# Retention products of scores and tokens for two heads at a time, in seven block products in place of eight

**Profile.** How to read it: one execution, slowest core, us unless ns; L and a number is a source line. 1 busy time by engine, 2 the same in 40 slices (tenths; PEclk the granted TensorE clock), 3 DMA queues, 4 the chain that set the end, 5 groups by cost and what they waited for, 6 DMA issues and landing times.

```text
span 974.0 us, 13261 instructions; the slowest of 8 cores (967.2 to 974.0 us)
## 1 busy us (share of the span) xinstructions
PE 956.5 (98%) x5393; PEld 920.3 (94%) x5393; DVE 569.2 (58%) x798; ACT 479.4 (49%) x686; POOL 0.9 (0%) x8
## 2 busy tenths in 40 slices
PE   8999999999999999999999999999999999999897
PEld 8999999999999999999999999999999998778685
DVE  4975554654545555462578455654332457888786
ACT  5865443454424454342464445544221434879775
POOL 0000000000000000000000000000000000000000
PEclk8999999999999999999999999999999999999999
DMA  8534333244332354351440345446442357079995
GB/s 266 187 92 131 105 108 109 66 128 127 92 108 66 109 156 127 104 170 51 130 131 1 130 151 149 137 139 202 122 123 82 108 145 231 8 239 327 327 317 187
DMA packets 37932, 138.46 MB, mean 142 GB/s; under 512 B 4720, under 2 KB 5104, under 8 KB 37360
## 3 DMA queue, kind: packets, MB, share of 16 engines
q1 hardware_dynamic: 37584, 137.06, 45.7%
q10 hardware_dynamic: 288, 0.55, 0.3%
HBM read 137.07 MB, written 0.52 MB: 141 GB/s over the span
## 4 chain that ended last, share of the span: by engine, by line
PE 86%; DVE 5%; DMA 4%; ACT 3%; issue 0%; SPq 0%; DVEq 0%; ACTq 0%
PE bank L718 28%; PE bank L720 27%; PE bank L719 27%; DMA w_late<-in_w_units 2%; DMA w_raw<-in_w_units 1%; DVE w_cut_lo L1437 1%; ACT h_rest_hi L1184 1%; PE bank L1078 1%; DMA y<-in_x_win 1%; PE bank L743 1%; ACT s_t L1342 0%; PE bank L819 0%; PE bank L820 0%; DVE pT_lo L1437 0%; DVE w_cut_behind_lo L1437 0%
## 5 line engine op out<-in xcount | busy, mean ns | idle before, releaser
L1437 DVE TENSOR_TENSOR w_cut_lo<-w_raw,w_cut_hi 128x1024 fp32r<-128x1024 f32 x127 | 154.8, 1224 | 99.1 <-ACT w_cut_hi L1172 99.0
L1172 ACT ACTIVATE w_cut_hi<-w_raw 128x1024 fp32r<-128x1024 f32 x127 | 132.6, 1050 | 51.4 <-PE bank L720 42.2
L718 PE MATMUL bank<-h_win_hi,w_cut_hi 128*128 128x384 f32 x224 | 75.9, 339 | 0.0
L719 PE MATMUL bank<-h_win_lo,w_cut_hi 128*128 128x384 f32 x224 | 75.5, 337 | 0.0
L720 PE MATMUL bank<-h_win_hi,w_cut_lo 128*128 128x384 f32 x224 | 75.4, 337 | 0.0
L718 PE MATMUL bank<-aT_hi,w_cut_hi 128*128 128x384 f32 x216 | 73.0, 338 | 0.0
L719 PE MATMUL bank<-aT_lo,w_cut_hi 128*128 128x384 f32 x216 | 72.9, 337 | 0.0
L720 PE MATMUL bank<-aT_hi,w_cut_lo 128*128 128x384 f32 x216 | 72.9, 337 | 0.0
L718 PE MATMUL bank<-hT_hi,w_cut_hi 128*128 128x384 f32 x180 | 60.9, 338 | 0.4 <-DVE hT_lo L1438 0.4
L720 PE MATMUL bank<-hT_hi,w_cut_lo 128*128 128x384 f32 x180 | 60.5, 336 | 0.0
L719 PE MATMUL bank<-hT_lo,w_cut_hi 128*128 128x384 f32 x180 | 60.5, 336 | 0.0
(11 more groups left out here) (366 smaller groups left out, 2635.6 us busy)
## 6 DMA issues: line engine op xcount, KB each, us to landing
w_raw<-in_w_units SPq DMA_DIRECT2D x167, 512.0 KB, 3.9
w_late<-in_w_units SPq DMA_DIRECT2D x45, 512.0 KB, 10.5
w_raw<-in_x_units SPq DMA_DIRECT2D x32, 512.0 KB, 3.9
x_rest_in<-in_x_rest SPq DMA_DIRECT2D x2, 1280.0 KB, 16.4
dist<-in_dist SPq DMA_DIRECT2D x1, 1536.0 KB, 23.0
x_res<-in_x_win SPq DMA_DIRECT2D x1, 1536.0 KB, 11.2
y<-in_x_win SPq DMA_DIRECT2D x3, 384.0 KB, 9.9
q_scale<-in_q_scale SPq DMA_DIRECT2D x1, 512.0 KB, 10.5
```

The lines of the kernel that those rows point to most:

```text
L718: pe.matmul(dst, stat[0], mov[0], start=first, stop=False)
L719: pe.matmul(dst, stat[0], mov[1], start=False, stop=False)
L1172: act.activation(unit(u, slice(None))[0], raw(u), ACT.Copy, scale=1.0 if scale is None else scale) \
L1437: return dve.tensor_tensor(dst, src, hi.bitcast(f32), ALU.subtract)
```

**Timings so far.**

| | before |
|---|---|
| median of the timed runs | 973.84 us |
| profiled execution, its time | 975.74 us |
| profiled execution, span of the slowest core | 974.0 us |
| spans of the 8 cores | 967.2 to 974.0 us |
| TensorE matmul busy | 956.5 us (98%), 5,393 recorded |
| VectorE busy | 569.2 us (58%) |
| ScalarE busy | 479.4 us (49%) |
| GpSimd busy | 0.9 us, 8 instructions |
| DMA | 138.46 MB, mean 142 GB/s |
| chain that ended last | TensorE 86%, VectorE 5%, DMA 4%, ScalarE 3% |

**Computes.**

```python
# layer 0, 4 heads, dk 256, dv 512, sequence 1024, d_model 1024
q, k, v, g = split(rms_norm(x) @ w_in)
fwd = sum over s <= t of gamma_f^(t-s) (q_t . k_s) v_s
bwd = sum over s >  t of gamma_b^(s-t) (q_t . k_s) v_s
o = fwd + bwd
o = o * rsqrt(mean(o * o) + EPS)                 # for each head
h = (silu(g) * o) @ w_out
# then residual, MLP (1024 -> 4096 -> 1024), layer 1: windowed attention and MLP
```

**Patch.** Two heads a and b become a pair. Their score matrices stand side by side as a 1024x768 operand, in four blocks (512 tokens x 384), and the tokens in four blocks of 512x512. Strassen's method (in Winograd's form of the sums) multiplies the blocks in seven steps in place of eight. Each step is four jobs "X" of 12 matmuls. New beside them:

- "T": six subtractions of score blocks for each pair, on VectorE (four of 128x768, two of 128x1536)
- "B": the hi and lo parts of one block (128x1536) for each step, two buffers in turn
- the left sums: SyncE loads the token blocks once more, GpSimd forms four combinations in two halves (eight operations of 128x1024), and SyncE stores them to DRAM, from where they come back as units. The loads of later units wait until all are stored; so do "T" and "B" of the first pair.
- partial results are added in fp32 by VectorE in SBUF ("X" in steps 1, 3, 4, 5, 6) or copied by ScalarE (steps 0, 2); three steps continue in the PSUM bank of an earlier one, and "AX" rounds the sums for the value projection
- keys, queries and scores of both heads come ahead of the seven steps; the masks' arguments ("MK") move from the old jobs "X" to the keys and gates, the exponentials ("ME") with them.

```diff
+LEFT = {0: (0, 0), 2: (0, 1), 6: (1, 1)}
+LEFT_SUMS = (1, 3, 4, 5)
+GOES_ON = {2: 0, 5: 3, 6: 4}
...
+    for pair in range(PAIRS):
+        a, b = 2 * pair, 2 * pair + 1
+        if pair:
+            gate(a, 0)
+        head_scores(a)
+        for u in range(2):
+            keys(b, u)
+        for u in range(2):
+            query(b, u)
+        for dt in range(1, 4) if pair else (3,):
+            gate(a, dt)
+        head_scores(b)
+        for step in range(STEPS):
+            for c in range(4):
+                job(("X", pair, step, c), ("X", pair, step, c // 2))
+        head_values(a)
+        gate(b, 0)
+        job(("R", "col", a))
+        gate(b, 1)
+        job(("R", "row", a))
+        gate(b, 2)
+        head_outputs(a)
+        if pair + 1 < PAIRS:
+            gate(b, 3)
+            head_values(b)
+            query(b + 1, 0)
+            job(("R", "col", b))
+            query(b + 1, 1)
+            job(("R", "row", b))
+            keys(b + 1, 0)
+            head_outputs(b)
...
+def beside():
+
+    ops = {}
+    for pair in range(PAIRS):
+        a, b = 2 * pair, 2 * pair + 1
+        for u in range(2):
+            for piece, some in enumerate(((0, 1), (2,), (3,))):
+                ops["K", b, u, piece] = [("MK", b, 4 * u + j) for j in some]
+        ops["Q", b, 1] = [("ME", b), ("B", pair, 0)]
+        for i in range(4):
+            ops["S", b, 2 * i + 1] = [("T", pair, i)]
+        ops["S", b, KT - 1] += [("B", pair, 1)]
+        ops["X", pair, 0, 1] = [("T", pair, 4)]
+        ops["X", pair, 1, 1] = [("T", pair, 5)]
+        for step in range(2, STEPS):
+            ops["X", pair, step - 2, 3] = [("B", pair, step)]
+        for c in range(4):
+            ops["X", pair, STEPS - 1, c] = [("AX", a, 2 * c), ("AX", a, 2 * c + 1)]
+        for k in range(KT):
+            ops["O", a, k] = [("AX", b, k)]
+        if pair + 1 < PAIRS:
+            for dt in range(4):
+                ops["G", b, dt] = [("MK", b + 1, 2 * dt), ("MK", b + 1, 2 * dt + 1)]
+            ops["R", "row", b] = [("ME", b + 1)]
+    return ops
...
+    elif name[0] == "X" and name[2] in GOES_ON:
+        m = JOB["X", name[1], GOES_ON[name[2]], name[3]]
+        BANK[n], BEFORE[n] = BANK[m], [m]
+        users[BANK[n]], since[BANK[n]] = [n], n
...
+            def left_combinations():
+
+                sp.wait_ge(x_summed, 3)
+                for t in range(2):
+                    if t:
+                        sp.wait_ge(left_stored, 16 * 4)
+                    for i, block in enumerate(((0, 0), (0, 1), (1, 0), (1, 1))):
+                        sp.dma_start(left[i][:, :], x_units[left_unit(block, t)]).then_inc(left_loaded, 16)
+                    for i, (buf, step) in enumerate(((4, 4), (2, 3), (0, 1), (1, 5))):
+                        sp.wait_ge(left_made, 4 * t + i + 1)
+                        sp.dma_start(left_sums[LEFT_SUMS.index(step), t], left[buf][:, :]).then_inc(left_stored, 16)
+                sp.wait_ge(left_stored, 16 * 8)
...
+            for t in range(2):
+                pool.wait_ge(left_loaded, 16 * 4 * (t + 1))
+                pool.tensor_tensor(left[4][:, :], left[0][:, :], left[2][:, :], ALU.subtract).then_inc(left_made, 1)
+                pool.wait_ge(left_made, 4 * t + 1)
+                pool.tensor_tensor(left[2][:, :], left[2][:, :], left[3][:, :], ALU.add).then_inc(left_made, 1)
+                pool.wait_ge(left_made, 4 * t + 2)
+                pool.tensor_tensor(left[0][:, :], left[2][:, :], left[0][:, :], ALU.subtract).then_inc(left_made, 1)
+                pool.wait_ge(left_made, 4 * t + 3)
+                pool.tensor_tensor(left[1][:, :], left[1][:, :], left[0][:, :], ALU.subtract).then_inc(left_made, 1)
...
-            def mix_tokens(n, h, c):
+            def mix_tokens(n, pair, step, c):
                 u = READS[n][0]
                 start(n)
                 unit_ready(u)
                 if c == 0:
-                    pe.wait_ge(s_ready, KT * h + KT)
-                for j in range(KT):
-                    mm = mm3(bank(n)[:, 0:WIN], unit(u, part(j)), cut(aT, j), j == 0, j == KT - 1)
+                    pe.wait_ge(b_ready, STEPS * pair + step + 1)
+                dst, b_part = bank(n)[:, 0:WIN], b_pairs[pair][step % 2]
+                for s in range(4):
+                    stat, mov = unit(u, part(2 * s + c % 2)), cut(b_part, s)
+                    pe.matmul(dst, stat[0], mov[0], start=s == 0 and step not in GOES_ON, stop=False, skip_group_check=True)
+                    pe.matmul(dst, stat[0], mov[1], start=False, stop=False, skip_group_check=True)
+                    mm = pe.matmul(dst, stat[1], mov[0], start=False, stop=s == 3, skip_group_check=True)
                 mm.then_inc(job_done, 1)
...
+            def round_part(_, pair, step):
+
+                if step == 0:
+                    read_out(act, JOB["S", 2 * pair, KT - 1])
+                    if pair:
+                        job_ended(act, JOB["K", 2 * pair + 1, 1, 2])
+                    else:
+                        act.wait_ge(left_stored, 16 * 8)
+                elif step == 5:
+                    read_out(act, JOB["S", 2 * pair + 1, KT - 1])
+                if step in (1, 3, 4, 6):
+                    act.wait_ge(t_made, 6 * pair + {1: 4, 3: 4, 4: 5, 6: 6}[step])
+                if step > 1:
+                    job_ended(act, JOB["X", pair, step - 2, 3])
+                act.activation(b_pairs[pair][step % 2][0][:, :, :], b_source(pair, step), ACT.Copy).then_inc(hi_done, 1)
+
+            def mix_tokens(n, pair, step, c):
+
+                if step in (0, 2):
+                    job_ended(act, n)
+                    act.activation(c_part(0, c if step else 4 + c), bank(n)[:, 0:WIN], ACT.Copy) \
+                       .then_inc(evacuated[BANK[n]], 1)
+
+            def mixed(_, h, c):
+
+                c_written(act, h, c)
+                if h % 2:
+                    job_ended(act, JOB["V", h - 1, 3])
+                else:
+                    act.wait_ge(b_ready, STEPS * (h // 2) + STEPS)
+                act.activation(axT[0][:, c, :], c_part(h % 2, c), ACT.Copy, scale=gains[:, 0, c:c + 1]).then_inc(hi_done, 1)
...
+            def score_sums(_, pair, i):
+
+                done, parts_ready = 6 * pair, STEPS * pair
+                if i < 4:
+                    read_out(dve, JOB["S", 2 * pair + 1, 2 * i + 1])
+                if i < 2:
+                    if pair == 0:
+                        dve.wait_ge(left_stored, 16 * 8)
+                    some = slice(2 * i, 2 * i + 2)
+                    dst, src, less = t_part[pair][:, some, :], a_all[:, 1, some, :], a_all[:, 0, some, :]
+                elif i < 4:
+                    dve.wait_ge(t_made, done + 2)
+                    dve.wait_ge(b_ready, parts_ready + 1)
+                    some, rest = slice(2 * i - 4, 2 * i - 2), slice(2 * i, 2 * i + 2)
+                    dst, src, less = a_all[:, 0, some, :], a_all[:, 1, rest, :], t_part[pair][:, some, :]
+                elif i == 4:
+                    dst, src, less = a_all[:, 1, 0:4, :], a_all[:, 1, 4:KT, :], a_all[:, 1, 0:4, :]
+                else:
+                    dve.wait_ge(t_made, done + 4)
+                    dve.wait_ge(b_ready, parts_ready + 3)
+                    dst, src, less = a_all[:, 0, 4:KT, :], a_all[:, 0, 4:KT, :], a_all[:, 0, 0:4, :]
+                dve.tensor_tensor(dst, src, less, ALU.subtract).then_inc(t_made, 1)
+
+            def part_rest(_, pair, step):
+
+                dve.wait_ge(hi_done, rounded["B", pair, step])
+                hi, lo = b_pairs[pair][step % 2]
+                minus(lo[:, :, :], b_source(pair, step), hi[:, :, :]).then_inc(b_ready, 1)
+
+            def mix_tokens(n, pair, step, c):
+
+                if step in (0, 2):
+                    return
+                before = {1: 0, 3: 1, 4: 3, 5: 1, 6: 1}[step]
+                dst = {1: (0, 4 + c), 3: (1, 4 + c), 4: (1, 4 + c), 5: (1, c), 6: (0, 4 + c)}[step]
+                src = {1: (0, 4 + c), 3: (0, 4 + c), 4: (1, 4 + c), 5: (0, 4 + c), 6: (0, 4 + c)}[step]
+                read_out(dve, JOB["X", pair, before, c])
+                job_ended(dve, n)
+                dve.tensor_tensor(c_part(*dst), c_part(*src), bank(n)[:, 0:WIN], ALU.add).then_inc(evacuated[BANK[n]], 1)
+
+            def mixed(_, h, c):
+
+                dve.wait_ge(hi_done, rounded["AX", h, c])
                 hi, lo = cut(axT, c)
-                bank_rest(n, lo, hi, gains[:, 0, c:c + 1])
-                if h + 1 < RH:
-                    decay_exponent(h + 1, c)
+                minus(lo, c_part(h % 2, c), hi, gains[:, 0, c:c + 1]).then_inc(ax_ready, 1)
```

More of the change, by code:

```diff
@@ L99, in schedule, with query, head_scores, head_values @@
     job(("Q", 0, 1), ("Q", 0, 1))
[L100 to L107, removed]
+    def query(h, u):
+        job(("Q", h, u), ("Q", h, u))
+    def head_scores(h):
         for j in range(KT):
             job(("S", h, j))
[L110 to L120, removed]
+    def head_values(h):
```

(100 more changed lines are left out.)

44 lines of the change are left out of this document (20 added, 24 removed), and 7 rows, old and new, of the table CUT_AT.

**Outcome.** Change in run time: +1.1%.

| | before | after |
|---|---|---|
| median of 5 timed runs | 973.84 us | 984.29 us |
| ratio to before (95% interval) | 1 | 1.0106 (1.0092 to 1.0119) |
| profiled execution, span of the slowest core | 974.0 us | 981.9 us |
| TensorE matmul busy, recorded | 956.5 us, 5,393 | 943.4 us, 5,297 |
| VectorE / ScalarE / GpSimd busy | 569.2 / 479.4 / 0.9 us | 610.9 / 493.9 / 21.5 us |

The change is 10.4 us slower, though TensorE lost the 96 matmuls that it was to lose.

The account below looks back on a forecast made before the run. TensorE was taken to bound the kernel: 973.8 less 16.4 us for fewer matmuls, plus 3 us (1 for dense steps, 2 for the first pair), gives about 961 us, with 80% between 956 and 971.

Parts of the forecast that it names:

- That TensorE sets the time: From 30 to 560 us: TensorE bounds the kernel, its matmuls having waited 0.6 us in all before the change.
- 96 matmuls fewer: In the products: 672 matmuls of 384 columns in place of 768, at 0.171 us each, 16.4 us off the path.
- The amount of new VectorE work: On VectorE, per pair of heads: T, B rests and twenty adds, less two cuts, about 19.4 us more in some 200.
- the items named for step 1: VectorE work in step 1: two cuts, four adds, B and T, about 8.5 us against a step of 8.2 us.
- those for step 6: VectorE work in step 6: two cuts, four adds, eight AX rests, about 9.5 us against a step of 8.2 us.
- On the mean that fits: VectorE over a pair of heads: about 19.4 us more work in some 200 us fits on the mean.
- the dense steps: Steps 1 and 6: VectorE work exceeds 8.2 us, units cut ahead and free banks absorb most; 1 us given.
- The risk of the first pair: First pair: first B waits for the left sums, evacuations and T follow, step 1 waits for the last T; 2 us.
- The guess of 45 us for the left sums: First pair: the left sums go through load, GpSimd and store twice, about 45 us, before the first B.
- The rival on the other side: DRAM chain ends 20 us or more after its first user needs it: about 978 us; slower by over 0.2%: 0.08.
- Its GpSimd term: In the 978 us rival: GpSimd is slow at 128x1024, and VectorE, which waits in order, is held with it.

**Why the prediction was wrong.**

The main cause of the measured outcome is the order in which the two in-order engines take the new work, not its amount. In the change, VectorE and ScalarE take a score part (the hi and lo copy of one block of scores, which in the first pair of heads waits for the left sums) and a cut of a unit (which waits for its load or for ScalarE) before they evacuate a gate and the scores that TensorE is waiting to have evacuated. With the same work, and the first pair's score parts and subtractions and two cuts moved behind the evacuations (with one more wait, for the safety of a buffer), the kernel took 968.1 us in place of 984.2, and 972.7 before the change.

- **That TensorE sets the time, and 96 matmuls fewer give 16.4 us.** The count is right: 5,393 recorded matmuls became 5,297. TensorE's busy time fell by 13.1 us only, as it worked 10 us at about half clock behind its stops (worth about 4.8 us, an estimate told below).
- **The amount of new VectorE work, 19.4 us for each pair of heads.** About right: VectorE's busy time rose by 41.7 us (569.2 to 610.9) for two pairs, where 38.8 was estimated, and the 1536-wide operations took 1.76 us as estimated. Two sums on single steps were a little off: the items named for step 1 add to 8.2 us and those for step 6 to 9.1, not 8.5 and 9.5, and the whole sum to 960.4, not 961. Neither changes the outcome.
- **"On the mean that fits", with 1 us for the dense steps.** This step failed. The work was weighed by sums over a stretch and never laid out in the order in which one engine takes it. TensorE waited at the second head's scores and at the step behind them in both pairs: 3.3 us for score evacuations and 2.7 us for score parts. With no left sums at all, so that nothing came late from DRAM, the kernel still took 975.1 us, 18.6 over the 956.5 that the kernel before less 16.4 would give. Leaving out the six subtractions of each pair as well gave 7.4 us of it. Moving one cut in the second pair from before the first score evacuation to behind the last, with all work kept, gave 4.7 us in that pair alone (968.5 to 963.8 us, median spans of cores with a granted clock of at least 0.98, on two chips that agree within 0.4 us on the kernel before); the waits there were 2.4 and 0.7 us, and the low clock behind them about 1.6. The cut waited 3.06 us for ScalarE, which was at a silu and a table load. So in the second pair what looked like a queue that is too long was one that started 4.3 us too late.
- **The risk of the first pair, 2 us.** This step failed in its size. That the first score part waits for the left sums, and that the score evacuations stand behind it, was named. But the cost was looked for at step 1, behind the last subtraction; it fell on a gate, which also stood behind that part and which TensorE needed evacuated before any score. The guess of 45 us for the left sums was good: first load at 63.3 us, last store done at 111.7, 48.4 us. But they began late, because SyncE reached them only behind the loads of other units, and their end held ScalarE for 8.7 us and then for 4.3 us more, the second time at the cut of a unit whose load stood behind the stores. On the slowest core TensorE's wait of 11.0 us and 2.5 us behind it follow. With no left sums at all the kernel took 9.1 us less. With the left sums kept, and their users moved behind the gate and the scores, it took 972.2 and 974.65 us in the two undisturbed executions, so the lateness of the data was mostly harmless and the standing in line before it was not.
- **The rival on the other side, 978 us if the left sums came 20 us late.** The way was the right one and the price too low: ScalarE's wait of 8.7 us, passed on through three orders, was enough for 984 us, together with the second pair's waits, which this rival did not have. Its GpSimd term was seen too, but as shorter delays of VectorE beside single GpSimd operations, told below.
- **Not in the prediction at all: the clock.** Behind the long stop the granted clock was 0.51 for 9 us, and 0.57 for 4 us behind the short one in the second pair, about 4.8 us of matmul time in all (an estimate: 6.5 us busy by 0.49 and 3.7 us by 0.43). The Trainium skill, "TensorE: Matmul & The Clock Gate", section "Part 1: The HAM clock gate (the "warmup" mystery)", says that an idle array falls back to 1.2 GHz and that activity lifts it to 2.4 GHz; the trace agrees with its 0.51 after the stop and 1.00 before. These two stops cost their length and something again behind them; a wait of 1.7 us near 219 us did not (granted clock 1.00 from 218 to 226).

What stays open: some 11.8 us between 968.1 and the 956.3 that 972.7 less 16.4 would give. In the best kernel's trace 10 us of waits remain (5.0 for the first score part, 2.4 for the head's gated rest, 1.4 at the scores), and a granted clock of 0.86 from 108 to 132 us. They were read on its slowest core, not tried. On that core ScalarE waited 5.6 us for the last store of the left sums, so there the data itself was late; on three cores with spans 5 us shorter the first of these waits is 2.5 us.

**What to carry to other kernels.**

When a change trades matmuls for operand work, write down for each in-order engine what stands ahead of the operations that free a PSUM bank, and give each of those predecessors its own latest input; the busy share (VectorE's 62% here) did not show it. Put work that waits for a slow transfer behind every operation that does not need it, and read the idle time before each operation and its releaser: an engine that is idle 11.6 us before an operation nobody needs yet is the sign. Price a long stop of the bottleneck at its length plus the matmuls at the lower clock behind it.

**What the runs showed of the hardware.**

GpSimd and VectorE held each other up, which the sum had at nothing. In the change, two rests of 384 columns took 3.43 us together while a GpSimd subtraction ran from 98.93 to 101.34 us (1.24 us for such a pair in the second pair of heads), and a cut of 1024 columns took 3.42 us at 80.16, beside GpSimd's operation of 79.89 to 82.49, in place of 1.22. GpSimd's own 128x1024 operations took 2.4 to 3.3 us:

```profile
98.33 3.43 DVE L1568 TENSOR_TENSOR qT_lo<-tmp,qT_hi 128x384 fp32r<-128x384 f32 x2
...
98.93 2.41 POOL L805 TENSOR_TENSOR left<-left,left 128x1024 f32<-128x1024 f32 x1 [13.10 <-DMA left<-in_x_units]
```

The Trainium skill, "SBUF — State Buffer", section "SBUF: two separate sides", describes the port pair that the two share as an exclusive lock, held for a whole instruction and also taken by a VectorE operation with two inputs in SBUF where the GpSimd operation reads SBUF; the trace agrees, as the rest and the subtraction both read two inputs in SBUF and the rests' extra 2.2 us are about one GpSimd operation (2.41).

With the left sums started early, this fell before the scores of the first head: on one core a cut took 3.26 us in place of 1.23 and two rests 4.20 in place of 1.02, and TensorE waited 4.6 us for the second of them. That kernel took 978.8 us against 975.1 with no left sums; how much of the 3.7 us is due to this no run tells, since loads and stores differ too.
